# A decoder trunk on one core: the slots of the S5 layer and of the expert routing are laid out anew

**Trace summary.** One profiled execution on the slowest core, in us unless ns is written; L12 is line 12 of the kernel. 1 busy time (PEld: TensorE's weight loads), 2 busy tenths in 40 slices (PEclk: granted clock), 3 DMA queues, 4 the chain that ended last, 5 costly groups with the idle time before them and its releaser, 6 DMA issues.

```text
span 1523.1 us, 19312 instructions
## 1 busy us (share of the span) xinstructions
PE 1111.5 (73%) x6048; PEld 367.6 (24%) x6048; DVE 1078.7 (71%) x2373; ACT 783.9 (51%) x2187; POOL 583.9 (38%) x517
## 2 busy tenths in 40 slices
PE   7997588777765677779877677677888655666675
PEld 3542133222211122223222123232322111111110
DVE  1356787669778699996466899999547866666554
ACT  1325454535545766774444777775534644444433
POOL 0024243423344444544433344444432444444440
PEclk9999599988776888889897698888998767676665
DMA  9459999999999999999999999999999999999995
GB/s 354 175 211 419 420 371 419 414 414 414 414 420 421 421 418 417 384 413 411 414 414 412 420 420 409 381 408 407 401 414 417 422 420 421 421 421 422 420 421 231
DMA packets 105418, 603.39 MB, mean 396 GB/s; under 512 B 9314, under 2 KB 9442, under 8 KB 39780
## 3 DMA queue, kind: packets, MB, share of 16 engines
q0 software_dynamic: 73728, 536.90, 85.6%
q1 hardware_dynamic: 31588, 65.26, 11.5%
HBM read 601.08 MB, written 1.05 MB: 395 GB/s over the span
## 4 chain that ended last, share of the span: by engine, by line
DMA 32%; PE 24%; DVE 23%; ACT 11%; issue 4%; DVEq 3%; ACTq 2%; POOL 1%; SPq 0%; POOLq 0%
DMA rings<-in_uv_dram,idx 25%; PE ps L725 11%; DVE rings L1336 8%; PE ps L940 7%; DMA wst<-in_wq_dram 4%; ACT dgs L677 2%; DMA dgs<-in_uv_dram,idx 2%; PE ps L928 2%; ACT wgt L674 2%; ACT L671 2%; POOL rings L465 1%; DVE mem L1247 1%; DVE dgs L1336 1%; PE ps L906 1%; DVE mem L1233 1%
## 5 line engine op out<-in xcount | busy, mean ns | idle before, releaser
L940 PE MATMUL ps<-rings,dgs 64*64 64x512 f32 x3648 | 597.2, 754 | 331.5 <-ACT dgs L677 330.9
L465 POOL DMA_INDIRECT rings<-in_uv_dram,idx x456 | 520.5, 1141 | 792.9 <-PE ps L940 684.4
L1336 DVE CUSTOM_DVE_ANT_0 rings<-rings,h 128x1024 f32<-128x1024 f32 x456 | 552.3, 1225 | 227.4 <-DMA rings<-in_uv_dram,idx 216.1
L671 ACT ACTIVATE gel<-dots 128x1 f32<-128x1 f32 x512 | 102.5, 200 | 508.2 <-DVE dots L1336 497.8
L940 PEld LDWEIGHTS ps<-rings,dgs 64*64 64x64 f32 x3648 | 120.1, 155 | 740.5 <-ACT dgs L677 646.2
L677 ACT ACTIVATE dgs<-cst,wgt 128x128 f32<-128x128 f32 x512 | 205.6, 402 | 36.9 <-issue 2.1
L725 PE MATMUL ps<-wst,hT 128*128 128x512 f32 x320 | 166.2, 660 | 17.1 <-ACT scr L569 8.6
L674 ACT ACTIVATE wgt<-gel,share 128x1 f32<-128x1 f32 x512 | 150.8, 295 | 37.4 <-issue 2.8
L940 PE MATMUL ps<-dgs 64*64 64x512 f32 x448 | 73.9, 736 | 40.3 <-ACT dgs L677 40.3
L465 POOL DMA_INDIRECT dgs<-in_uv_dram,idx x56 | 62.2, 1111 | 75.7 <-PE ps L940 65.4
L725 PEld LDWEIGHTS ps<-wst,hT 128*128 128x128 f32 x320 | 61.9, 207 | 116.8 <-issue 112.9
(11 more groups left out here) (195 smaller groups left out, 1017.5 us busy)
## 6 DMA issues: line engine op xcount, KB each, us to landing
wst<-in_wq_dram SPq DMA_DIRECT2D x15, 2048.0 KB, 28.2
wst<-in_w_out_dram SPq DMA_DIRECT2D x4, 2048.0 KB, 24.4
wst<-in_glu_w_dram SPq DMA_DIRECT2D x4, 2048.0 KB, 31.2
rings<-in_uv_dram,idx POOLq DMA_INDIRECT x456, 16.2
rings<-in_w_in_dram SPq DMA_DIRECT2D x3, 2048.0 KB, 16.7
rings<-in_w_in_dram SPq DMA_DIRECT2D x2, 1024.0 KB, 9.2
dgs<-in_w_in_dram SPq DMA_DIRECT2D x1, 2048.0 KB, 19.4
vec<-in_vecs_dram SPq DMA_DIRECT2D x3, 512.0 KB, 18.2
```

The costliest lines, as they stand in the source:

```text
L465: nc.gpsimd.indirect_dma_start(out=ring[g % RING], out_offset=None, in_=(uv_0, uv_1)[n // (T * PH)], in_offset=bass.IndirectOffsetOnAxis(a ...
L671: A.activation(gel[i][:, every], dots[i][:, every], ACT.Gelu_apprx_tanh)
L940: ins = PE.matmul(ps[64 * b:64 * b + 64, 4 + 2 * t + half, :], diag[rows, g % DIAGS, rows], ring[g % RING][rows, D + b * BANK:D + (b + 1) ...
L1336: V.tensor_tensor_reduce(out=u, in0=u, in1=h[:, t, :], scale=1.0, scalar=0.0, op0=ALU.mult, op1=ALU.add, accum_out=dots[n % 2][:, s:s + 1] ...
```

**Old kernel.**

- time, median of 3 runs: 1524.86 us (1524.03 to 1525.92)
- profiled execution: 1524.86 us, span 1523.1 us
- busy DVE / PE / ACT / POOL: 1078.7 / 1111.5 / 783.9 / 583.9 us
- DMA moved: 603.39 MB, 536.90 MB of it by the 512 gathers
- mean over the span: 396 GB/s

**Reference program.**

```python
for layer in range(2):
    h = rmsnorm(x, norm_mix_g[layer])
    x = x + (hybrid_ab(h, ...) if layer % 2 == 0 else s5_block(h, ...))
    h = rmsnorm(x, norm_ffn_g[layer])
    x = x + peer(h, peer_wq[layer], peer_subkeys[layer], peer_u[layer], peer_v[layer])
return rmsnorm(x, final_norm_g)

def s5_block(h, ...):             # 64 groups of 16 channels, 64 complex states per group
    xr, xi = input map of h to the states
    sr, si = associative_scan over the 256 tokens of s[t] = a * s[t-1] + x[t]   # a complex
    g = gelu(output map of (sr, si) + d_skip * h)
    return g * sigmoid(g @ glu_w + glu_b)

def peer(h, wq, subkeys, u_tab, v_tab):   # 8 heads, 16 experts out of 128 * 128 for each token and head
    q = (h @ wq) split in two halves per head; scores = q . subkeys
    top 16 of each half, top 16 of their 256 sums -> idx, gate = softmax
    act = gelu(h . u_tab[idx]);  y = sum over k of gate * act * v_tab[idx]
```

**Modification.** Only the table of slots changes; every engine runs the same instructions. Relative to the start slot of a tile (128 or 256) and to the slot of a block: `s5_turns` of block 0 goes from + 4 to + 3, `s5_frac` from + 7 to + 4, `s5_tables` from + 8 to + 6; blocks start at + 11 in place of + 13; inside a block `s5_cmat` goes from + 3 to + 4, `s5_turns` from + 1 to + 3, `s5_tables` from + 5 to + 6 (`s5_frac` stays at + 4); `hT_copy` of the mixer norms from + 7 to + 6 behind `norm_sq`; GLU, the norm behind it and the queries two slots earlier. In a route `route_pairs` goes from + 1 to + 2 and `route_best` from + 5 to + 4, and the routes of the groups 13 to 26 start in other slots.

```diff
--- before.py
+++ after.py
@@ -70,10 +70,10 @@
 
 
 
-ROUTE = (("route_keys", 0), ("route_pairs", 1), ("route_best", 5), ("route_exp", 6), ("route_index", 6),
+ROUTE = (("route_keys", 0), ("route_pairs", 2), ("route_best", 4), ("route_exp", 6), ("route_index", 6),
          ("route_gate", 8), ("route_share", 9))
-ROUTE_AT = {1: 0, 2: 16, 3: 26, 4: 40, 5: 50, 6: 72, 7: 80, 8: 88, 9: 96, 10: 104, 11: 112, 12: 120, 13: 152, 14: 170,
-            15: 188, 16: 236, 17: 244, 18: 252, 19: 262, 20: 280, 21: 298, 22: 316, 23: 334, 24: 364, 25: 372, 26: 380,
+ROUTE_AT = {1: 0, 2: 16, 3: 26, 4: 40, 5: 50, 6: 72, 7: 80, 8: 88, 9: 96, 10: 104, 11: 112, 12: 120, 13: 134, 14: 150,
+            15: 166, 16: 234, 17: 242, 18: 250, 19: 260, 20: 276, 21: 292, 22: 308, 23: 324, 24: 362, 25: 370, 26: 378,
             27: 400, 28: 416, 29: 432, 30: 448, 31: 464}
 ROUTE_ALL = [(name, 0) for name, _ in ROUTE]
 
@@ -116,7 +116,7 @@
 
     def mix_norm(n, slot, m):
         for i, name in enumerate(("norm_sq", "norm_ms", "norm_sd", "norm_r", "norm_d", "norm_T", "hT_copy")):
-            at(n, slot + i + (i == 6), (name, m))
+            at(n, slot + i, (name, m))
 
     def product(n, slot, name, *which):
         at(n, slot, (name, *which, 0, 3))
@@ -159,33 +159,33 @@
         g = PH * (t + 1)
         at(g, 2, ("y_sum", 2 + 2 * t))
         mix_norm(g, 3, 4 + 2 * t)
-        at(g, 4, ("s5_turns", t, 0))
-        at(g, 7, ("s5_frac", t, 0))
-        at(g, 8, ("s5_tables", t, 0))
+        at(g, 3, ("s5_turns", t, 0))
+        at(g, 4, ("s5_frac", t, 0))
+        at(g, 6, ("s5_tables", t, 0))
         for c in range(KC):
-            slot = 13 + 9 * c
+            slot = 11 + 9 * c
             at(g, slot - 1 if c == 0 else slot - 2, ("s5_in", t, c))
             at(g, slot, ("s5_decay", t, c))
             at(g, slot + 1, ("s5_rot", t, c))
             at(g, slot + 2, ("s5_sum", t, c))
             at(g, slot + 5, ("s5_scan", t, c))
-            at(g, slot + 3, ("s5_cmat", t, c))
+            at(g, slot + 4, ("s5_cmat", t, c))
             at(g, slot + 6, ("s5_back", t, c))
             if c + 1 < KC:
-                at(g, slot + 1, ("s5_turns", t, c + 1))
+                at(g, slot + 3, ("s5_turns", t, c + 1))
                 at(g, slot + 4, ("s5_frac", t, c + 1))
-                at(g, slot + 5, ("s5_tables", t, c + 1))
+                at(g, slot + 6, ("s5_tables", t, c + 1))
             at(g, slot + 7, ("s5_out", t, c))
             if c % 4 == 3:
                 at(g, slot + 8, ("s5_gelu", t, c // 4))
         for b in range(2):
-            at(g, 84 + 2 * b, ("glu_mm", t, b, 0, 4))
-            at(g, 85 + 2 * b, ("glu_mm", t, b, 4, 8), ("gate_T", t, b))
-            at(g, 88 + 2 * b, ("glu_sig", t, b))
-            at(g, 89 + 2 * b, ("glu_sum", t, b))
-        norm(g, 92, 5 + 2 * t)
+            at(g, 82 + 2 * b, ("glu_mm", t, b, 0, 4))
+            at(g, 83 + 2 * b, ("glu_mm", t, b, 4, 8), ("gate_T", t, b))
+            at(g, 86 + 2 * b, ("glu_sig", t, b))
+            at(g, 87 + 2 * b, ("glu_sum", t, b))
+        norm(g, 90, 5 + 2 * t)
         for b in range(4):
-            query(g, 98 + 6 * b, 2 + t, b)
+            query(g, 96 + 6 * b, 2 + t, b)
     at(24, 2, ("y_sum", 6))
     norm(24, 3, 8)
     for n, slot in ROUTE_AT.items():
```

**Predicted.** Gathers bound the kernel, with DMA waiting for DVE in S5. New stalls less what the ring hides lose 6.3 us more in tile 0 and 10.6 in tile 1: 1524.9 + 16.9 = 1541.8, said as 1542, range 1530 to 1555.

**Outcome.** New time over old: 1.016, so slower.

The changed kernel takes 1548.79 us (median of 4 runs, 1546.57 to 1550.75) against 1524.7 us (the three runs of the table and a fourth): ratio 1.016, 95% interval 1.0143 to 1.0176, some 24 us slower. The forecast was 1542, with 1530 to 1555 as its range. The profiled execution took 1546.82 us with a span of 1545.1.

The account below looks back on a forecast made before the run.

Parts of the forecast that it names:

- What bounds the kernel: Gathers at some 420 GB/s bound it; in the S5 stretches DMA waits for DVE, losing 12.6 us.
- (a): s5_turns one slot ahead of s5_frac: DVE stalls 1.9 us each, counted in ten blocks and each tile's first frac.
- the sum: DVE work plus waits, less DMA time and 7 us hidden, in S5: tile 0 loses 6.3 us more, tile 1 10.6.
- (b): s5_tables behind the weights of slot + 5: s5_rot waits in blocks without a route go, 11 us of DVE time at most.
- (c): Head of each tile, tables ahead of norm_d: DVE waits 4.5 and 3.7 us at hT_copy, bounds 0 and 6.
- (d): Routes inside S5 16 slots apart, before 18, and earlier: uses the idle head, packs three routes into 45 slots.
- the ring's 7 us: Gather buffering in S5 hides 7 us of DVE's excess per tile, with 5.2 and 8.5 as ends.
- absorbed: Rival: turns and frac meet without a wait, 6.8 us lost against 12.6, 1519 us; chance 9 in 100.
- ACT is late too: Rival: ACT reaches the turns one stage late, stall 2.9 us, 12 us more, 1554; chance 13 in 100.
- The two table loads fewer: Expected in the profile after: two table loads fewer, as two Exp stages share a slot with the tables.
- The signs: Profile after: s5_frac idle near 25 us, hT waits 3 to 5 us, GB/s under 400 in slices 15-17, 24-28.

Follow-up runs that it names:

- four: Kernel before with s5_turns at + 3 alone: 1552.51 us, ratio 1.0192; with s5_cmat at + 4 as well: 1536.91 us, ratio 1.0081.
- five: Kernel before with s5_tables of blocks 1 to 7 at + 6 alone: 1519.25 us, ratio 0.9966.
- six: Kernel before with only the routes 13 to 15 and 19 to 23 in the change's slots, 16 apart and earlier: 1523.24 us, ratio 0.9996.
- three: Changed kernel with s5_turns at + 1 and, for block 0, s5_frac at + 6 and s5_tables at + 8: 1520.41 us, ratio 0.9979.
- one: Changed kernel with s5_turns of the next block back at + 1: 1529.57 us, ratio 1.0036; at + 2: 1533.73 us, ratio 1.0061.
- two: Changed kernel with s5_tables of block 0 back at + 8: 1539.89 us, ratio 1.0107.

**Why the prediction was right, and where it was off.**

- *What bounds the kernel*: shown. All of the difference lies in the two S5 stretches, and each wait taken from DVE there came back as time.
- *(a) The stall at frac, 1.9 us each*: right in mechanism, place and size. Forecast near 25 us in up to 16 waits; 28.0 in 15, 1.9 us each (1.82 in the rows). It was worth 19.2 us in the blocks, where the sum had ten times 1.9. That the two agree is no proof of the ten: 24.6 us of wait in 13 blocks were paid at 0.78, not ten in full and the others at nothing. The prediction priced `s5_cmat`'s move at nothing and looked only at its user `s5_out`; the move is worth 15.6 us to a kernel with turns at + 3 (four), since it takes 1.4 us from ahead of the turns. The sum was not hurt, as it was worked out with cmat already behind.
- *(b) Tables at + 6 remove the wait of rot*: right, the wait is zero. Alone it is worth 5 us (five).
- *(c) The wait at hT, 4.5 and 3.7 us, at most 6*: right in place, too small: 6.4 and 5.8, 4.0 us more in all. The term that was mis-sized is PE's, 1.1 + 2.25 us, which took 1.98 + 3.67: the 1.1 was read from the wrong expert, and `norm_T` ran at a lower granted clock than in the row of before. The upper bound of 6 was passed in tile 0 by 0.4.
- *(d) and the ring's 7 us*: the step that the sum had worst. It let packed routes gain about 6 us ("absorbed" case, 1519). Alone they gain nothing (six). Without the new waits the same sum gives 1524.9 - 12.6 + 0.9 = 1513; the kernel with all of them mended took 1520.4 (three). This is the 7 us between 1542 and 1548.8. What was hidden in the kernel before (5.2 and 8.5) was taken for a constant of the ring. That it depends on how the work lies fits six, but is not shown.
- *The new waits in total*: 28.6 us in the sum (1542 less 1513), 28.4 measured (1548.8 less 1520.4), and that close by luck. The sum had 31.0 us of new waits (twelve at frac, two at hT), paid at 0.9; 37.4 us came, paid at 0.76. The sum also left the 0.6 us of the first frac out of tile 1.
- *The rivals*: "absorbed" is excluded by one and two. "ACT is late too" did not happen in the changed kernel (1.9 us on the mean, 2.4 at most, not 2.9), but it did with cmat ahead of the turns. The two table loads fewer are there (56 loads at L671 in place of 58); what they moved no run tells. The range held, and the time lies at the upper edge of the 1530 to 1549 of the forecast.
- *The signs*: GB/s fell below 400 in slices 14 to 16, one earlier than forecast in tile 0, and in 24 to 28 as forecast; the waits at hT went past the 3 to 5 us.
- *What stays open*: why packed routes cost up to 4 us at equal waits. Neighbouring slots then hold route and S5 stages together; that such bursts drain the ring is argued from the windows. Spreading the routes in tile 0 raised its rate (413 and 417), but not the time, and no run changed a single burst. What remains lost at 1519 us was not looked for.

**What to carry to other kernels.**

In engines that go in order through a common list of stages, a producer stage on one engine and its consumer on another need a distance measured in the consumer's time: the producer's work from its last own wait to its signal, with all that stands ahead of it in the same slot, less what the consumer does in between. What is left is a stall, and if the consumer is the engine the transfers wait for, it is paid for the most part: here at 0.7 to 1 us of time for each us. Before moving a stage, write down for each pair what stands ahead of the producer as well as what lies between; a harmless looking move of a third stage can be worth more than the one that was meant. What a buffer hid in one order should not be counted on in another: here the sum that did so came out 7 us too fast.

**What was not expected of the hardware.**

The TensorE clock made a wait of one engine longer. In the changed kernel PE idled 4.34 us ahead of the expert at 501.87, the granted clock was 0.50 from 500 to 504 us and 0.60 from 504 to 508, and `norm_T` took 3.67 us. In the kernel before, where PE had been busy 3.49 of the 4 us ahead, it was 0.93 there and `norm_T` took 2.25; with the tables moved out of the way (two) it took 2.05 at 1.00. Matmul durations for a sum are to be read at the clock that the new order will leave, and from the very matmuls that stand in the chain.
